# Weight units loaded in pairs with rows of 8192 bytes, and two instead of four experts fetched as separate halves

## The diff under test

The host lays the units out in pairs, so that a partition's part of two units is one row of 8192 bytes, and the sync engine loads two units (1 MB) with one DMA, with one semaphore for both. A pair waits until both of its slots are free. Units 38 and 39 (`SINGLES`), the last two of the first query round, stay single loads, cut from their pair. The second set of keys is loaded after units 44 and 45; before, it came after unit 46.
At the end, experts 28 and 29 become ordinary gathers of 8192-byte rows. Experts 30 and 31 stay separate: both down rows are issued at the landing of gather 26, and both up rows at the landing of gather 27.

```diff
+SINGLES = WQ0 + KC - 2
-LATE = 4
+LATE = 2
...
-        loaded = [sem(f"loaded{s}") for s in range(RING)]
+        loaded = [sem(f"loaded{s}") for s in range(HOMES)]
+        single_loaded = [sem(f"single_loaded{i}") for i in range(2)]
...
         def wait_unit(eng, n):
-            eng.wait_ge(loaded[n % RING], 16 * (n // RING + 1))
+
+            if n in (SINGLES, SINGLES + 1):
+                eng.wait_ge(single_loaded[n - SINGLES], 16)
+            else:
+                eng.wait_ge(loaded[n // 2 % HOMES], 16 * (n // RING + 1))
...
-            def load(n):
-                sp.dma_start(ring[:, n % RING, :], stream[n]).then_inc(loaded[n % RING], 16)
+            def load_pair(n):
+
+                at = n % RING
+                sp.dma_start(ring[:, at:at + 2, :].rearrange("p a d -> p (a d)"), stream[n // 2]
+                             ).then_inc(loaded[n // 2 % HOMES], 16)
+
+            def load_singles():
+
+                for i in range(2):
+                    sp.dma_start(ring[:, (SINGLES + i) % RING, :], stream[SINGLES // 2][:, i * D:(i + 1) * D]
+                                 ).then_inc(single_loaded[i], 16)
...
-            for n in range(UNITS):
+            for n in range(0, UNITS, 2):
                 if n >= RING:
 
-                    sp.wait_ge(unit_used, n - RING + 1)
-                load(n)
+                    sp.wait_ge(unit_used, n - RING + 2)
+                if n == SINGLES:
+                    load_singles()
+                else:
+                    load_pair(n)
...
-                if n in (CONV0, UNITS - 2):
+                if n in (CONV0, UNITS - 4):
...
             for i in range(LATE):
                 wait_home(GATHERS - LATE + i)
-                wait_down(pool, GATHERS - LATE + i - DEPTH)
+                wait_down(pool, GATHERS - LATE - DEPTH)
                 pool.indirect_dma_start(
                     down_of(GATHERS - LATE + i), None, halves,
                     bass.IndirectOffsetOnAxis(ap=late_rows[:, 0, i:i + 1], axis=0)).then_inc(late_down[i], 16)
+            wait_down(pool, GATHERS - LATE - DEPTH + 1)
             for i in range(LATE):
-                wait_down(pool, GATHERS - LATE + i - 1)
                 pool.indirect_dma_start(
                     up_of(GATHERS - LATE + i), None, halves,
                     bass.IndirectOffsetOnAxis(ap=late_rows[:, 1, i:i + 1], axis=0)).then_inc(late_up[i], 16)
...
+    stream = np.ascontiguousarray(stream.reshape(UNITS // 2, 2, P, D).transpose(0, 2, 1, 3)).reshape(UNITS // 2, P, 2 * D)
```

## The computation

```python
h = rmsnorm(x, norm_mix_g)
b_gate, c_gate, h_c, q, k, v = jnp.split(h @ w_in, ...)          # w_in 1024 x 3072
y_conv = short_conv_mixer(b_gate, c_gate, h_c, conv_w)
y_attn = moba_attention(q, k, v)
x = x + concat(rmsnorm(y_conv), rmsnorm(y_attn)) @ w_out         # w_out 1024 x 1024
# peer_ffn on h = rmsnorm(x), for each token and each of 8 heads:
qry = (h @ w_query).reshape(..., 8, 256)                         # w_query 1024 x 2048
s1, s2 = qry[..., :128] @ sub_keys1.T, qry[..., 128:] @ sub_keys2.T
# the top 16 of each, then the top 16 of their 256 pair sums -> eidx, g = softmax
u  = expert_down[eidx]                                           # 16384 x 1024
act = gelu(einsum("chkd,cd->chk", u, h))
vv = expert_up[eidx]                                             # 16384 x 1024
x = x + einsum("chk,chkd->cd", g * act, vv)
# at the end a final rmsnorm
```

## Baseline

| | us |
|---|---|
| median of 3 runs (lowest, highest) | 198.64 (198.46, 198.87) |
| the profiled execution, its time | 197.95 |
| its span on the slowest core (core 3) | 196.2 |
| spans of the eight cores | 193.1 to 196.2 |

### One profiled run, no edit

How to read it: one execution, slowest core, us unless ns; L and a number is a source line. 1 busy time by engine, 2 the same in 40 slices (tenths; PEclk the granted TensorE clock), 3 DMA queues, 4 the chain that set the end, 5 groups by cost and what they waited for, 6 DMA issues and landing times.

```text
span 196.2 us, 2107 instructions; the slowest of 8 cores (193.1 to 196.2 us)
## 1 busy us (share of the span) xinstructions
PE 100.9 (51%) x810; PEld 51.0 (26%) x810; DVE 85.8 (44%) x213; ACT 39.3 (20%) x70; POOL 51.8 (26%) x45
## 2 busy tenths in 40 slices
PE   0089999999975746834127002673123330333072
PEld 0078988743431302401003001121001110011011
DVE  1277534001263200883340989863553543527501
ACT  2376444033320401022004021100000000001301
POOL 1003244000000000160533234342534425346500
PEclk9999999999999675795555555555555555555555
DMA  4999999999999999999999999999999999997760
GB/s 123 281 306 329 355 332 327 345 352 332 284 322 355 330 343 351 336 336 341 322 296 314 324 351 329 344 346 337 342 341 341 347 337 341 349 317 268 201 246 27
DMA packets 13170, 61.31 MB, mean 313 GB/s; under 512 B 1604, under 2 KB 1860, under 8 KB 9576
## 3 DMA queue, kind: packets, MB, share of 16 engines
q0 software_dynamic: 5184, 33.56, 50.8%
q1 hardware_dynamic: 7832, 27.60, 42.7%
q10 hardware_dynamic: 144, 0.01, 0.1%
HBM read 61.04 MB, written 0.13 MB: 312 GB/s over the span
## 4 chain that ended last, share of the span: by engine, by line
DMA 61%; PE 24%; issue 4%; POOL 4%; DVE 3%; ACT 2%; POOLq 1%; SPq 0%; DVEq 0%; ACTq 0%
DMA ring<-in_experts,expert 44%; DMA ring<-in_stream 14%; DMA ring<-in_experts,late_rows 3%; PE psum L681 3%; PE psum L666 3%; PE psum L740 2%; PE psum L721 2%; PE psum L723 2%; PE psum L722 2%; POOL ring L306 2%; PE psum L690 1%; PE psum L691 1%; PE psum L689 1%; POOL ring L321 1%; POOL ring L316 1%
## 5 line engine op out<-in xcount | busy, mean ns | idle before, releaser
L666 PE MATMUL psum<-ring,spread 128*32 128x256 f32 x256 | 31.4, 634 | 65.2 <-DVE spread L626 58.5
L306 POOL DMA_INDIRECT ring<-in_experts,expert x28 | 34.2, 1222 | 97.8 <-DVE expert L591 48.1
L619 DVE SCALAR_TENSOR_TENSOR ring<-ring,x_wide 128x1024 f32<-128x1024 f32 x32 | 38.7, 1223 | 32.5 <-DMA ring<-in_experts,expert 32.4
L666 PEld LDWEIGHTS psum<-ring,spread 128*32 128x32 f32 x256 | 9.2, 156 | 86.8 <-DVE spread L626 70.2
L418 ACT ACTIVATE gelu<-dots,stats 128x2 f32<-128x2 f32 x16 | 4.7, 296 | 74.9 <-DVE ring L619 74.9
L666 PE MATMUL psum<-ring,ffn_T 128*32 128x256 f32 x128 | 13.3, 534 | 10.0 <-DMA ring<-in_stream 9.7
L251 POOL TENSOR_TENSOR lo<-ring,hi 128x1024 fp32r<-128x1024 f32 x3 | 7.2, 2392 | 26.3 <-ACT hi L340 26.3
L681 PE MATMUL psum<-h_T,ring 128*128 128x256 f32 x16 | 6.7, 609 | 10.4 <-DMA ring<-in_stream 10.4
L666 PEld LDWEIGHTS psum<-ring,ffn_T 128*32 128x32 f32 x128 | 4.2, 141 | 17.5 <-DMA ring<-in_stream 15.9
L552 DVE MAX8 top<-psum 128x8 f32<-128x128 f32 x4 | 1.0, 290 | 17.7 <-PE psum L818 17.7
L340 ACT ACTIVATE hi<-ring 128x1024 fp32r<-128x1024 f32 x7 | 7.4, 1057 | 5.8 <-PE psum L691 4.0
(11 more groups left out here) (155 smaller groups left out, 143.3 us busy)
## 6 DMA issues: line engine op xcount, KB each, us to landing
ring<-in_stream SPq DMA_DIRECT2D x48, 512.0 KB, 18.4
x_T<-in_all_T SPq DMA_DIRECT2D x2, 512.0 KB, 7.5
squares_keys<-in_keys SPq DMA_DIRECT2D x2, 512.0 KB, 18.2
ring<-in_experts,expert POOLq DMA_INDIRECT x28, 11.6
x_own<-in_residual SPq DMA_DIRECT2D x1, 128.0 KB, 18.3
ring<-in_experts,late_rows POOLq DMA_INDIRECT x8, 7.2
out_x<-x_att SPq DMA_DIRECT2D x1, 128.0 KB, 1.7
mask<-in_hidden SPq DMA_DIRECT2D x1, 64.0 KB, 12.4
```

Of the source, the lines that this page charges most:

```text
L306: pool.indirect_dma_start(ring[:, 2 * home(g):2 * home(g) + 2, :].rearrange("p a d -> p (a d)"), None, experts, bass.IndirectOffsetOnAxis( ...
L619: dve.scalar_tensor_tensor(down_of(g), down_of(g), 1.0, x_wide[:, :, :].rearrange("p c n -> p (c n)"), ALU.mult, ALU.mult, accum_out=dots[ ...
L666: done = pe.matmul(target[c * OWN:(c + 1) * OWN, :], left, rows[:, c * QUARTER:(c + 1) * QUARTER], start=start, stop=stop)
```

## On the chip

Change in run time: -1.3%.

| | kernel before | changed kernel |
|---|---|---|
| median, us | 198.55 (4 runs) | 195.65 (195.17 to 196.34, 4 runs) |
| ratio | | 0.9871, 95% interval 0.9846 to 0.9897 |
| profiled execution, time and span of its slowest core, us | 197.95, 196.2 | 195.74, 193.9 (core 1) |

The account below looks back on a forecast made before the run. The prediction took the DMA engines to bound the kernel almost everywhere, with only the tail leaving them idle. From 198.64 us it took 3.4 for the tail and 0.3 for the stream, 0 for the start: 194.9 us, range 193.3 to 196.8.

Parts of the forecast that it names:

- the tail: After gather 27 lands: 3.34 MB at 337 GB/s take 9.9 us instead of 13.8; 3.4 of the 3.9 us saved is kept.
- the weight stream: Paired weight loads: 8192-byte rows gain up to 1.8 us over 25.2 MB if rows are the cause; 0.3 us counted.
- the start: First weight units: unit 0 lands with unit 1, 1.6 us later, but TensorE's slack before 75.0 hides it; 0 counted.
- an uneven end: End of the tail: allowance that lowers the saving from 3.9 us to the 3.4 us kept.
- The bound for a single row: Last up row: issued at 179.3 with 6.82 us to land, it ends at 186.1, below the 187.0 of the bytes.
- The strongest counter-case: Stream slows from 344 to 329 GB/s (3.3 us), start's 1.6 us shows, tail gives 3.4: about 200.1 us; slower had 0.07.

## Review

### Why the total came out right and its terms wrong

The prediction was 194.9 us, made of 3.4 us saved in the tail, 0.3 us in the weight stream and nothing lost at the start. Measured were 195.65 us. The total lay in its range, but that is luck: the tail alone gave 1.4 us, 2.0 less than its term, and the stream alone 1.8, 1.5 more than its term, and the two errors nearly cancel. **The main cause of the gain is two effects of about the same size.** With the paired stream of 8192-byte rows alone the kernel took 197.10 us against 198.89 (ratio 0.9908); with the tail's change alone (two experts split instead of four, and their up rows issued right after gather 27) it took 197.50 (0.9926).

**What bounds the kernel.** The prediction took the DMA engines as the bound everywhere but in the tail. The runs agree. TensorE's first matmul moved by 1.5 us (median of the cores, 9.6 to 11.1) and the kernel still gained; giving the first unit back its own load put the matmul at 9.8 and left the ratio at 0.9862, against 0.9871. So the start's term of nothing fits, though the interval of that run (0.9821 to 0.9903) leaves room for a few tenths of a microsecond.

**The tail: mechanism right, term mis-sized.** The prediction said that up rows issued at the landing of gather 27 keep the engines busy, and priced the 3.34 MB left at that point at 337 GB/s, 9.9 us, with 0.5 us for an uneven end. It is the mechanism: four split experts again, but with their bytes issued at the same landings, kept the gain (ratio 0.9876), while two split experts with the old waits lost all that the tail gives and more (0.9963, against 0.9908 with the paired stream and the old tail) and showed 3 us at 53 GB/s. Before, GpSimd issued five rows one after another from the landing of gather 27 on, the last at 183.92; in the changed kernel it issues two, the last at 178.32. But the stretch from gather 27 to the last up row took 12.32 us on the traced core, against 13.77 before. Two things make up the 2.4 us that the price lacked:
- The engines don't finish together. They were 97% busy up to 184.0; then the share fell through 0.85, 0.64 and 0.24 to 0.06, and the last 4.3 us moved 0.72 MB, which at 337 GB/s would be 2.1 us. That is 2.2 us lost, where the prediction had put 0.5. The trace before showed a drain already (shares 0.52 and 0.06 in its last two microseconds), which cost about 1 us: 0.24 MB in the last 1.8 us, worth 0.7 us at 337 GB/s. It was averaged into the 289 GB/s of the window from 184.0 to 190.8.
- Up to 184.0 the engines moved 312 GB/s, not 337, though busy: 8 us of that cost another 0.6 us. Against it stand 3.22 MB left instead of 3.34, worth 0.4 us.

The bound for a single row failed in the same way: it took the old 6.82 us from issue to landing for a row with more bytes ahead of it. In those 6.82 us the engines moved 1.98 MB, the row's own 0.52 included. The same row, issued 5.6 us earlier, took 10.0 us, in which they moved 2.42 MB and ran through the longer drain. Counted from the landing of gather 27 the row went out 4.6 us earlier and landed 1.45 us earlier: the rest became a longer wait in the queue.

The page "DMA: Bandwidth & Descriptors" of the Trainium skill, section "Why a DMA increments its semaphore by 16 and not by 1", says that a DMA runs on up to 16 engines that finish independently, and that only the full count means that all data has landed. By that rule the slowest engine sets the landing; the trace agrees so far as the mean busy share falls over four microseconds before it. The views used here don't part the engines, so which of them were late isn't shown.

**A second path at the end.** Not in the prediction: the last down row (issued 175.73, landed 185.82) is followed by a dot of 1.25 us, gelu, weighting and 1.98 us of matmuls. This chain ends at 189.71. The last up row, in SBUF by 188.34, needs 1.1 us of matmuls and would have ended near 189.5. So it costs only some 0.2 us here (over the eight cores the last expert matmul ends 1.12 to 1.37 us after the last up row's landing, median 1.32, where it was 1.12 before), but it caps what a still earlier up row could give.

**The stream: right bound, wrong guess inside it.** The prediction read 329 GB/s for the stream's queue and 337 for the queue with 8192-byte rows, worked out up to 1.8 us if the rows are the reason, and then counted 0.3. They are the reason. With the same pairs and loads but rows of 4096 bytes the ratio was 0.9928, as with the tail's change alone (0.9926): all of the stream's gain gone. From 20 to 60 us, where only the stream loads, the rate (median of the cores) was 328 GB/s in this kernel and 335.5 in one with long rows on the same chip, 330 in the kernel before and 340 in the changed one. At 330 and 340, 25.2 MB take 76.4 and 74.1 us; the run with the stream's change alone gained 1.8. The first query's result was copied out at 74.6 us instead of 75.6 (median of the cores). The strongest counter-case, longer rows slowing the stream from 344 to 329 GB/s, rested on one window of 18.6 us and had the wrong sign.

The Trainium skill, "DMA: Bandwidth & Descriptors", section "Why small descriptors are slow (HBM only)", gives trn2's DMA engine a fixed overhead of about 3 cycles a packet beside 32-byte beats. As an estimate from that page, 3 cycles on 128 are 2.3% and on 256 are 1.2%, so longer rows would win 1.2%. The direction agrees with the traces; they show 3.0% and 2.3%, so the measurement is larger than this overhead alone makes it.

**What stays open.** The two parts multiply to 0.983, the changed kernel has 0.987 and the two other kernels with both parts 0.986 and 0.988. The single medians nearly add up (1.4 and 1.8 us against 2.9). The intervals of plus or minus 0.003 to 0.004 don't settle whether part of one gain is lost beside the other. Why the engines move less per busy share in the tail (312 GB/s at 0.97) isn't shown either.

### What to carry to other kernels

When a kernel is bound by its DMA engines, price an emptied tail with its drain: bytes left over full rate, plus the last few microseconds in which the busy share falls (here 2.2 us, and about 1 us before the change), and take issue-to-landing from a row with as many bytes ahead of it as the new one will have. A pair of adjacent slots filled with one long row a partition instead of two is worth a trial even where every slice shows the engines at 9 tenths: busy isn't the same as moving bytes at the best rate. When a term has a measured upper bound and an open cause, as the stream's 1.8 us, the range should carry the whole bound, and a run with that part alone tells which end holds. A total inside its range doesn't show that the terms are right.

### What the runs showed of the hardware that wasn't expected

- At 98 to 101% busy DMA engines, rows of 8192 bytes moved 340 GB/s and rows of 4096 bytes 330 in the same window (medians of eight cores); on another chip 335.5 and 328. Loads of 1 MB instead of 512 KB with the short rows gave nothing that the intervals show (ratios 0.9928 and 0.9926).
- A 512 KB indirect load took 6.1 us to land while the engines moved 1.05 MB, 6.8 us while they moved 1.98 MB, and 10.0 us while they moved 2.42 MB. The end of the last burst has the engines mostly idle, at a cost of about 1 us before and 2.2 us in the changed kernel.
- In the two kernels GpSimd took 0.94 to 1.46 us to issue one of these late loads, and at least 0.27 us passed between two: five of them in a row put the last one 6.2 us behind the first in the kernel before.
